# The last norm of a decoder step, done tile by tile inside the block of the value stage

## The chip, the cores and the metric

One core of a Trainium2 chip. The metric is the device time of one execution in microseconds; the median of some runs is given with its lowest and highest. The profile comes from one more execution, recorded by the hardware profiler.

## The reference, cut to what matters

One decoder layer for 512 prompt tokens and 32 sample tokens (8 sequences of 4) of width 1024. Attention gives `h`; then comes a layer of 16,384 one-neuron experts, of which each token uses 128 (8 heads, the best 16 each), and a last norm.

```python
def rmsnorm(x, g):
    x32 = x.astype(jnp.float32)
    y = x32 * lax.rsqrt(jnp.mean(x32 * x32, axis=-1, keepdims=True) + RMS_EPS)
    return (y * g.astype(jnp.float32)).astype(x.dtype)

# in peer(): eidx and g are each token's experts and their weights
hid = jnp.einsum("thkd,td->thk", u_tab[eidx], xt)
a = g * jax.nn.gelu(hid, approximate=False)
return jnp.einsum("thk,thkd->td", a, v_tab[eidx])

# at the end
hp = hp + peer(rmsnorm(hp, g_ffn), ...)
hs = hs + peer(rmsnorm(hs, g_ffn), ...)
y_prompt = rmsnorm(hp, g_final)
y_sample = rmsnorm(hs, g_final)
```

## The kernel before, in words

`h` holds the residual stream in SBUF as five token tiles of 128 partitions by 1024: tile 0 to 3 are the prompt, tile 4 has the 32 samples. The kernel is written engine by engine: each engine has its own list of instructions in an order written by hand, and the engines meet at semaphores. The stages route, gate and value stand in one block (L2173), each as one function per engine, called one after the other; so an engine goes from one stage to the next when its own list comes to it.

The value stage computes the sum over experts in two ways. Prompt tiles 1 to 3 go densely: for each of the 128 expert tiles (128 experts, 512 KB of `v_experts`) a weight matrix `a` (gate times hidden value, experts by 384 tokens) is multiplied with the expert rows. Values and weights are split into a high and a low part, so each product is three matmuls (`mm3`, L226 to L228), 18 for an expert tile: three token tiles, two halves of the width, three products. They add up in PSUM, in `va[0]`, `va[1]`, `va[2]`. SP loads the expert tiles (L2060, four buffers) and, once for every four of them, the hidden values and gates (L1738, L1739); ScalarE rounds the high parts (`vhi` L1755, `ahi` L1763), VectorE makes the weights (L1751) and the low parts (`vlo` L1759, `alo` L1767). Prompt tile 0 and the samples go expert by expert: GpSimd gathers 128 rows at a time by an indirect DMA (L1747, 160 in all), and VectorE adds each, weighted per partition, to `acc0` in PSUM (L2097) or to `acc_s` in SBUF (L2102). `acc0` starts as tile 0 of `h` and goes back to it at the stage's end (L2083); `acc_s` has each sample's sum spread over four partitions, which a matmul with `slot_sum` brings together (L2220). `over_bodies` runs the 128 expert tiles as eight bodies of 16: the first, a loop of six, and the last written out.

At the end of VectorE's list the three dense sums are added to tiles 1 to 3 of `h`, after a wait for the last matmul of all (L2129 to L2131). Then the block ends and a second block (L2214) does the last norm. Its loads, matmuls and instructions begin when every engine has left the first. SP loads the gain `g_final` to all partitions (512 KB, L2258) into a buffer of the gates; PE sums the samples and VectorE adds them to tile 4; ScalarE squares the five tiles with a sum along each row (L2248); VectorE makes the mean plus epsilon of all five at once (L2230); ScalarE takes the root (L2250); VectorE inverts and refines it in five small operations (`rsqrt_refined`, L218 to L222); ScalarE scales each tile into `y` (L2254), VectorE multiplies each by the gain (L2237); SP stores the four prompt tiles with one DMA (2,048 KB, L2260) and the samples with another (128 KB, L2262), and waits for both.

Of the kernel before, what the change touches and what calls it, by code (L numbers as in the profile page):

```python
# [29 lines left out]
ACT = mybir.ActivationFunctionType  # L30
# [39 lines left out]
def build(nc, A, O):  # L70
# [21 lines left out]
    with ctx:  # L92
# [1943 lines left out]
        with ExitStack() as st:  # L2036
# [6 lines left out]
            def over_bodies(eng, step):  # L2043

                step(0, True, False)
                with eng.Fori(0, NB - 2) as j:
                    step(j + 1, False, False)
                step(NB - 1, False, True)

            def value_on_sync(sp):  # L2050
                def body(b, first, last):
                    for q in range(BT // GT):
                        g = b * (BT // GT) + q
                        if not (first and q < 2):
                            sp.wait_ge(xs["alo"], (g - 1) * GT)
                            load_gates(sp, g, q % 2)
                        if not (first and q < 2):
                            for i in range(GT):
                                sp.wait_ge(xs["vlo"], (g - 1) * GT + i + 1)
                                sp.dma_start(vw[:, i], A["v_experts"][g * GT + i]).then_inc(vld[i], 16)  # L2060

                for i in range(2):
                    sp.wait_ge(ge_stored[i], 8 * NK + 16)
                over_bodies(sp, body)

            def value_on_scalar(act):
                act.wait_ge(gs["dot"], SR * ROW)
                nc.scalar.activation(acc0[:], h[:, 0], ACT.Copy).then_inc(xs["init"], 1)

                def body(b, first, last):  # L2070
                    for i in range(BT):
                        m = b * BT + i
                        c = i % GT
                        if first and i < GT:
                            continue
                        act.wait_ge(vld[c], 4 * (m - c) + 16)
                        act.wait_ge(xs["vmm"], m - GT + 1)
                        round_v(act, c)
                        round_a(act, m, c, i // GT % 2)

                over_bodies(act, body)
                act.wait_ge(xs["s0"], SR * SG + 1)
                nc.scalar.activation(h[:, 0], acc0[:], ACT.Copy)  # L2083

            def value_on_vector(dve):
                dve.wait_ge(xs["init"], 1)
                dve.sem_inc(xs["s0"], 1)
                dve.wait_ge(xs["clear"], 1)
# [37 lines left out]
                            rest_of_a(dve, m, c, par)  # L2126

                over_bodies(dve, body)
                dve.wait_ge(xs["vmm"], NK)  # L2129
                for t in range(TDT):  # L2130
                    nc.vector.tensor_tensor(h[:, t + 1], h[:, t + 1], va[t][:].rearrange("p a b -> p (a b)"), ALU.add)  # L2131

            def value_on_gpsimd(pool):
                pool.wait_ge(gs["mm"], NI * N2 + RING)
# [13 lines left out]
            def value_on_tensor(pe):  # L2148
                def body(b, first, last):
                    for i in range(BT):  # L2150
                        m = b * BT + i
                        c = i % GT
                        pe.wait_ge(xs["vlo"], m + 1)
                        pe.wait_ge(xs["alo"], m + 1)
                        start, stop = first and i == 0, last and i == BT - 1
                        for t in range(TDT):
                            cols = slice(t * P, (t + 1) * P)
                            if start and t == 0:
                                pe.wait_ge(gs["ev"], NI * N2 + 2)
                            if start and t == 1:  # L2160
                                pe.wait_ge(gelu_done, NK + 2)
                            if start and t == 2:
                                pe.wait_ge(gs["dot"], SR * ROW)
                            for f in range(2):
                                out = va[t][:, f]
                                half = slice(f * SEQ, (f + 1) * SEQ)
                                ins = mm3(out, ahi[:, c, cols], alo[:, c, cols], vhi[:, c, half], vlo[:, c, half], start, stop)
                        ins.then_inc(xs["vmm"], 1)

                over_bodies(pe, body)  # L2170


        with ExitStack() as st:  # L2173
            block = st.enter_context(nc.Block())

            @block.sync
            def _(sp):
                route_on_sync(sp)
                gate_on_sync(sp)
                value_on_sync(sp)  # L2180

            @block.gpsimd
            def _(pool):
# [4 lines left out]
            @block.scalar  # L2188
            def _(act):
                route_on_scalar(act)  # L2190
                gate_on_scalar(act)
                value_on_scalar(act)

            @block.tensor
            def _(pe):
                route_on_tensor(pe)
                gate_on_tensor(pe)
                value_on_tensor(pe)

            @block.vector  # L2200
            def _(dve):
                route_on_vector(dve)
                gate_on_vector(dve)
                value_on_vector(dve)
        far.close()
        with ExitStack() as st:  # L2206
            y = sb(st, "y", [P, TT, D])
            sq, gf = (x[:].rearrange("p i t -> p (i t)")[:, :D] for x in early_gates)
            ssq = sb(st, "fssq", [P, TT])
            root = sb(st, "froot", [P, TT])  # L2210
            rtmp = sb(st, "frtmp", [P, TT])
            tp = ps(st, "ftp", [P, 2, SEQ])
            s = {n: sem("n_" + n) for n in ("ld", "tr", "sq", "ms", "root", "inv", "scaled", "y", "chain", "sum", "out")}
            block = st.enter_context(nc.Block())  # L2214

            @block.tensor
            def _(pe):
                pe.wait_ge(x2r_spread, 16 * SG)
                for f in range(2):
                    last = nc.tensor.matmul(tp[:NS, f], slot_sum[:], acc_s[:, f * SEQ:(f + 1) * SEQ], start=True, stop=True)  # L2220
                last.then_inc(s["tr"], 1)

            @block.vector
            def _(dve):
                nc.vector.memset(ssq[:], 1.0).then_inc(s["ms"], 1)  # L2225
                dve.wait_ge(s["tr"], 1)
                nc.vector.tensor_tensor(h[:NS, TT - 1], h[:NS, TT - 1], tp[:NS].rearrange("p a n -> p (a n)"),
                                        ALU.add).then_inc(s["sum"], 1)
                dve.wait_ge(s["sq"], TT)
                nc.vector.tensor_scalar(ssq[:], ssq[:], 1.0 / D, EPS, ALU.mult, ALU.add).then_inc(s["ms"], 1)  # L2230
                dve.wait_ge(s["root"], 1)
                rsqrt_refined(dve, ssq[:], root[:], rtmp[:], s["chain"]).then_inc(s["inv"], 1)
                dve.wait_ge(s["ld"], 16)
                for t in range(TT):
                    r = rows(t)
                    dve.wait_ge(s["scaled"], t + 1)  # L2236
                    nc.vector.tensor_tensor(y[:r, t], y[:r, t], gf[:r], ALU.mult).then_inc(s["y"], 1)  # L2237

            @block.scalar
            def _(act):  # L2240
                act.wait_ge(s["ms"], 1)
                for t in range(TT):
                    r = rows(t)
                    if t == TT - 1:
                        act.wait_ge(s["sum"], 1)
                    if t:
                        act.wait_ge(s["sq"], t)  # L2247
                    nc.scalar.activation(sq[:r], h[:r, t], ACT.Square, accum_out=ssq[:r, t:t + 1]).then_inc(s["sq"], 1)  # L2248
                act.wait_ge(s["ms"], 2)
                nc.scalar.activation(root[:], ssq[:], ACT.Sqrt).then_inc(s["root"], 1)  # L2250
                act.wait_ge(s["inv"], 1)
                for t in range(TT):
                    r = rows(t)
                    nc.scalar.activation(y[:r, t], h[:r, t], ACT.Copy, scale=ssq[:r, t:t + 1]).then_inc(s["scaled"], 1)  # L2254

            @block.sync
            def _(sp):
                sp.dma_start(gf, A["g_final"].broadcast_to([P, D])).then_inc(s["ld"], 16)  # L2258
                sp.wait_ge(s["y"], TT - 1)
                sp.dma_start(O["y_prompt"].rearrange("(t p) d -> p t d", p=P), y[:, 0:TT - 1]).then_inc(s["out"], 16)  # L2260
                sp.wait_ge(s["y"], TT)
                sp.dma_start(O["y_sample"], y[:NS, TT - 1]).then_inc(s["out"], 16)  # L2262
                sp.wait_ge(s["out"], 32)
        value.close()
        query.close()
        tables.close()
# [108 lines left out]
```

## Time and profile before

| | |
|---|---|
| median of 3 runs | 1844.42 us (1844.13 to 1845.44) |
| profiled execution | 1850.88 us, of which its span 1849.3 |
| PE busy | 1706.3 us (92% of the span) |
| VectorE busy | 1399.3 us (76%) |
| ScalarE busy | 776.1 us (42%) |
| GpSimd busy | 583.9 us (32%) |
| moved by DMA | 470.82 MB, 255 GB/s over the span |

Times in the rows are microseconds from the start of the span. PE is TensorE's matmuls, PEld its weight loads, DVE is VectorE, ACT is ScalarE, POOL is GpSimd, SP is SyncE; SPq marks a DMA that SP issues. Matmuls overlap: one begins before the one before it is recorded as ended. A busy time is an average over stages with different limits; the page says of the last stage only that DMA engines, PE and VectorE are all near full there. The profiled execution took longer than the runs, so differences, not totals, are carried from one to the other.

### The profile page before, as it was taken

What the parts mean: (1) busy time and instruction counts of PE and PEld (TensorE: products, weight loads), DVE (VectorE), ACT (ScalarE), POOL (GpSimd) and SP (SyncE); (2) the same over time, 40 slices, a digit from 0 to 9 for tenths busy, and PEclk for the clock granted to TensorE, in tenths of its full rate; (3) what the DMA queues carried; (4) which work ended last, traced back from release to release, by engine and by line L of the source; (5) the groups of instructions that cost most, each with busy time, mean ns of one, the idle gap of its engine ahead of it and who ended that gap; (6) DMA issues with size and microseconds to landing.
All of it is one profiled execution on the core that took longest, in us unless ns stands there. A gap on an engine that the chain in (4) does not pass through costs nothing. (4 is left out here: it accounts for less than half of the span.)

```text
span 1849.3 us, 30271 instructions
## 1 busy us (share of the span) xinstructions
PE 1706.3 (92%) x9914; PEld 1499.0 (81%) x9914; DVE 1399.3 (76%) x3172; ACT 776.1 (42%) x1195; POOL 583.9 (32%) x515
## 2 busy tenths in 40 slices
PE   5997898689799999998998999996999999999995
PEld 3997743339699999998998999996888888888883
DVE  3234247624459999979997999997888999989895
ACT  3222034311343443336775777773333333333334
POOL 0010180000245453464423333433433333333330
PEclk9998899899799999999998999998999999999997
DMA  3342361153334332349998999999999999999992
GB/s 113 98 166 104 99 215 52 61 185 132 88 115 148 107 141 80 132 164 370 400 357 297 392 361 354 414 385 349 382 382 383 383 386 382 381 380 385 381 381 96
DMA packets 195215, 470.82 MB, mean 255 GB/s; under 512 B 17922, under 2 KB 100482, under 8 KB 192558
## 3 DMA queue, kind: packets, MB, share of 16 engines
q1 hardware_dynamic: 124014, 240.30, 37.0%
q0 software_dynamic: 50944, 178.96, 25.6%
q10 hardware_dynamic: 20160, 50.34, 7.0%
q8 instruction: 52, 0.85, 0.2%
q14 instruction: 45, 0.37, 0.1%
HBM read 411.97 MB, written 61.32 MB: 256 GB/s over the span
## 5 line engine op out<-in xcount | busy, mean ns | idle before, releaser
L226 PE MATMUL hp<-mid_hi,uhi 128*128 128x384 f32 x1024 | 359.8, 351 | 31.4 <-DVE ulo L1889 26.4
L227 PE MATMUL hp<-mid_lo,uhi 128*128 128x384 f32 x1024 | 348.7, 341 | 0.0
L228 PE MATMUL hp<-mid_hi,ulo 128*128 128x384 f32 x1024 | 347.2, 339 | 0.0
L226 PE MATMUL va<-vhi,ahi 128*128 128x512 f32 x768 | 299.3, 390 | 0.4 <-DVE alo L1767 0.4
L228 PE MATMUL va<-vhi,alo 128*128 128x512 f32 x768 | 298.8, 389 | 0.0
L227 PE MATMUL va<-vlo,ahi 128*128 128x512 f32 x768 | 298.8, 389 | 0.0
L1747 POOL DMA_INDIRECT gathered<-in_v_experts,idx_row x160 | 187.0, 1169 | 337.0 <-DVEq L2100 282.2
L226 PEld LDWEIGHTS hp<-mid_hi,uhi 128*128 128x128 f32 x1024 | 195.7, 191 | 38.5 <-DVE ulo L1889 30.5
L1321 ACT ACTIVATE uhi<-uw 128x1024 fp32r<-128x1024 f32 x128 | 135.7, 1060 | 167.4 <-PE hp L228 115.8
L1755 ACT ACTIVATE vhi<-vw 128x1024 fp32r<-128x1024 f32 x128 | 134.8, 1053 | 155.5 <-DMA vw<-in_v_experts 149.0
L228 PEld LDWEIGHTS hp<-mid_hi,ulo 128*128 128x128 f32 x1024 | 195.8, 191 | 0.0
L227 PEld LDWEIGHTS hp<-mid_lo,uhi 128*128 128x128 f32 x1024 | 195.7, 191 | 0.0
L226 PEld LDWEIGHTS va<-vhi,ahi 128*128 128x128 f32 x768 | 144.2, 188 | 32.2 <-issue 2.4
L1759 DVE TENSOR_TENSOR vlo<-vw,vhi 128x1024 fp32r<-128x1024 f32 x128 | 155.9, 1220 | 18.4 <-ACT vhi L1755 18.2
L228 PEld LDWEIGHTS va<-vhi,alo 128*128 128x128 f32 x768 | 144.2, 188 | 29.9
L227 PEld LDWEIGHTS va<-vlo,ahi 128*128 128x128 f32 x768 | 144.2, 188 | 29.7
L1325 POOL TENSOR_TENSOR ulo<-uw,uhi 128x1024 fp32r<-128x1024 f32 x49 | 123.5, 2521 | 139.9 <-ACT uhi L1321 139.8
L2097 DVE SCALAR_TENSOR_TENSOR acc<-gathered,crow,acc 128x1024 f32<-128x1024 f32 x128 | 164.1, 1282 | 0.7 <-DVE acc L2097 0.7
L1387 POOL DMA_INDIRECT gathered<-in_u_rows,idx_row x96 | 98.6, 1027 | 179.5 <-DVE hrow L1407 120.3
L1980 ACT ACTIVATE gst<-ggp 128x512 f32<-128x512 f32 x96 | 107.9, 1128 | 39.7 <-PE ggp L1809 39.4
L1407 DVE CUSTOM_DVE_ANT_0 gathered<-gathered,x2p 128x1024 f32<-128x1024 f32 x96 | 114.1, 1211 | 12.0 <-DMA gathered<-in_u_rows,idx_row 12.0
L1865 DVE TENSOR_SCALAR og<-iota,chunkT 128x128 f32<-128x128 f32 x384 | 122.9, 362 | 0.0
(333 smaller groups left out, 3401.9 us busy)
## 6 DMA issues: line engine op xcount, KB each, us to landing
uw<-in_u_experts SPq DMA_DIRECT2D x128, 512.0 KB, 5.9
vw<-in_v_experts SPq DMA_DIRECT2D x128, 512.0 KB, 10.7
hidden_values<-gelu_out ACTq DMA_DIRECT2D x128, 192.0 KB, 5.3
gate_matrix<-gst ACTq DMA_DIRECT2D x12, 2048.0 KB, 11.2
hd<-hidden_values SPq DMA_DIRECT2D x16, 768.0 KB, 9.2
gt<-gate_matrix SPq DMA_DIRECT2D x16, 768.0 KB, 14.5
uw<-hidden_values SPq DMA_DIRECT2D x16, 768.0 KB, 9.1
uw<-gate_matrix SPq DMA_DIRECT2D x16, 768.0 KB, 14.4
```

The costliest lines, as they stand in the source:

```text
L226: nc.tensor.matmul(out, a_hi, b_hi, start=first, stop=False)
L227: nc.tensor.matmul(out, a_hi, b_lo, start=False, stop=False)
L228: return nc.tensor.matmul(out, a_lo, b_hi, start=False, stop=last)
L1321: nc.scalar.activation(uhi[:, i], uw[:, r], ACT.Copy).then_inc(u_hi, 1)
L1325: nc.gpsimd.tensor_tensor(ulo[:, i], uw[:, r], uhi[:, i].bitcast(F32), ALU.subtract).then_inc(u_lo, 1)
L1407: nc.vector.tensor_tensor_reduce(out=buffers[to], in0=buffers[to], in1=x2p[:, b // SG], scale=1.0, scalar=0.0, op0=ALU.mult, op1=ALU.add, ...
L1747: nc.gpsimd.indirect_dma_start(gb[:, b], None, v_table, bass.IndirectOffsetOnAxis(ap=idx_row[:, slot, b:b + 1], axis=0)).then_inc(row_land ...
L1755: nc.scalar.activation(vhi[:, c], vw[:, c], ACT.Copy).then_inc(xs["vhi"], 1)
L1759: nc.vector.tensor_tensor(vlo[:, c], vw[:, c], vhi[:, c].bitcast(F32), ALU.subtract).then_inc(xs["vlo"], 1)
L1865: last = nc.vector.tensor_scalar(og[:, i % RING, k], iota[:], col(0), col(2), ALU.is_equal, ALU.mult)
L1980: nc.scalar.activation(gst[:, u, :, 4 * r:4 * r + 4].rearrange("p i t -> p t i"), gp[i % 2][:], ACT.Copy).then_inc(gs["ev"], 1)
L2097: nc.vector.scalar_tensor_tensor(acc0[:], gb[:, c], crow[:, q, c:c + 1], acc0[:], ALU.mult, ALU.add).then_inc(xs["s0"], 1)
```

## The change

The second block goes. The norm's steps become functions of each engine that run after that engine's value stage, in the same block.

On PE a semaphore `tile` rises in the last pass after each of the three token tiles; the matmul with `slot_sum` follows the value matmuls and writes into `acc0` once that is copied out. On VectorE the residual sums are added tile by tile behind that semaphore. Mean, root and inverse are made in three groups (tiles 0 to 2, tile 3, tile 4) instead of one. Tiles 1 to 4 get both factors, the inverse root per row and the gain, in one pass in place (`scalar_tensor_tensor`); tile 0 gets the gain on VectorE before and the inverse root on ScalarE. A root of the set-up values stands ahead of the squares. Each tile is stored by its own DMA, from `h`, in the order 1, 0, 3, 2, 4. The gain has a buffer of its own and is loaded at the head of SP's value stage; `sq` and the small tiles are new, `y` is gone.

```diff
--- before.py
+++ after.py
@@ -2047,6 +2047,95 @@
                     step(j + 1, False, False)
                 step(NB - 1, False, True)
 
+            ns = {n: sem("n_" + n) for n in ("ld", "set", "tile", "sample", "first", "sum", "sq", "mean", "root", "inv", "y", "chain", "out", "gain", "y0")}
+            ssq, root, rtmp = (sb(st, "f" + n, [P, TT]) for n in ("ssq", "root", "rtmp"))
+            gf = sb(st, "fgain", [P, D])
+            sq = sb(st, "fsq", [P, D])
+            steps = ((0, TT - 2), (TT - 2, TT - 1), (TT - 1, TT))
+
+            def sum_samples(pe):
+                pe.wait_ge(x2r_spread, 16 * SG)
+                pe.wait_ge(ns["first"], 1)
+                pe.wait_ge(xs["s1"], SR + 1)
+                for f in range(2):
+                    ins = nc.tensor.matmul(acc0[:NS, f * SEQ:(f + 1) * SEQ], slot_sum[:], acc_s[:, f * SEQ:(f + 1) * SEQ], start=True, stop=True)
+                ins.then_inc(ns["sample"], 1)
+
+            def final_on_vector(dve):
+                def add(t, source):
+                    nc.vector.tensor_tensor(h[:rows(t), t], h[:rows(t), t], source, ALU.add).then_inc(ns["sum"], 1)
+
+                def mean(g):
+                    a, b = steps[g]
+                    dve.wait_ge(ns["sq"], b)
+                    nc.vector.tensor_scalar(ssq[:, a:b], ssq[:, a:b], 1.0 / D, EPS, ALU.mult, ALU.add).then_inc(ns["mean"], 1)
+
+                def invert(g):
+                    a, b = steps[g]
+                    dve.wait_ge(ns["root"], g + 2)
+                    rsqrt_refined(dve, ssq[:, a:b], root[:, a:b], rtmp[:, a:b], ns["chain"], 4 * g).then_inc(ns["inv"], 1)
+
+                def scale(t, g):
+                    r = rows(t)
+                    dve.wait_ge(ns["inv"], g + 1)
+                    nc.vector.scalar_tensor_tensor(h[:r, t], h[:r, t], ssq[:r, t:t + 1], gf[:r], ALU.mult, ALU.mult).then_inc(ns["y"], 1)
+
+                dve.wait_ge(ns["ld"], 16)
+                dve.wait_ge(ns["sq"], 1)
+                nc.vector.tensor_tensor(h[:, 0], h[:, 0], gf[:], ALU.mult).then_inc(ns["gain"], 1)
+                for t in range(TDT):
+                    dve.wait_ge(ns["tile"], t + 1)
+                    add(t + 1, va[t][:].rearrange("p a b -> p (a b)"))
+                mean(0)
+                invert(0)
+                scale(1, 0)
+                mean(1)
+                dve.wait_ge(ns["sample"], 1)
+                add(TT - 1, acc0[:NS])
+                invert(1)
+                scale(3, 1)
+                mean(2)
+                scale(2, 0)
+                invert(2)
+                scale(4, 2)
+
+            def final_on_scalar(act):
+                def square(t):
+                    if t:
+                        act.wait_ge(ns["sum"], t)
+                        act.wait_ge(ns["sq"], t)
+                    nc.scalar.activation(sq[:rows(t)], h[:rows(t), t], ACT.Square, accum_out=ssq[:rows(t), t:t + 1]).then_inc(ns["sq"], 1)
+
+                def square_root(g):
+                    a, b = steps[g]
+                    act.wait_ge(ns["mean"], g + 1)
+                    nc.scalar.activation(root[:, a:b], ssq[:, a:b], ACT.Sqrt).then_inc(ns["root"], 1)
+
+                act.wait_ge(xs["s0"], SR * SG + 1)
+                nc.scalar.activation(h[:, 0], acc0[:], ACT.Copy).then_inc(ns["first"], 1)
+                act.wait_ge(ns["set"], 1)
+                nc.scalar.activation(root[:], ssq[:], ACT.Sqrt).then_inc(ns["root"], 1)
+                act.wait_ge(ns["first"], 1)
+                act.wait_ge(ns["root"], 1)
+                square(0)
+                square(1)
+                square(2)
+                square_root(0)
+                square(3)
+                square_root(1)
+                act.wait_ge(ns["gain"], 1)
+                act.wait_ge(ns["inv"], 1)
+                nc.scalar.activation(h[:, 0], h[:, 0], ACT.Copy, scale=ssq[:, 0:1]).then_inc(ns["y0"], 1)
+                square(4)
+                square_root(2)
+
+            def final_on_sync(sp):
+                for t, ready, n in ((1, "y", 1), (0, "y0", 1), (3, "y", 2), (2, "y", 3), (4, "y", 4)):
+                    sp.wait_ge(ns[ready], n)
+                    to = O["y_sample"] if t == TT - 1 else O["y_prompt"][t * P:(t + 1) * P]
+                    sp.dma_start(to, h[:rows(t), t]).then_inc(ns["out"], 16)
+                sp.wait_ge(ns["out"], 16 * TT)
+
             def value_on_sync(sp):
                 def body(b, first, last):
                     for q in range(BT // GT):
@@ -2061,6 +2150,7 @@
 
                 for i in range(2):
                     sp.wait_ge(ge_stored[i], 8 * NK + 16)
+                sp.dma_start(gf[:], A["g_final"].broadcast_to([P, D])).then_inc(ns["ld"], 16)
                 over_bodies(sp, body)
 
             def value_on_scalar(act):
@@ -2079,10 +2169,9 @@
                         round_a(act, m, c, i // GT % 2)
 
                 over_bodies(act, body)
-                act.wait_ge(xs["s0"], SR * SG + 1)
-                nc.scalar.activation(h[:, 0], acc0[:], ACT.Copy)
 
             def value_on_vector(dve):
+                nc.vector.memset(ssq[:], 1.0).then_inc(ns["set"], 1)
                 dve.wait_ge(xs["init"], 1)
                 dve.sem_inc(xs["s0"], 1)
                 dve.wait_ge(xs["clear"], 1)
@@ -2126,9 +2215,6 @@
                             rest_of_a(dve, m, c, par)
 
                 over_bodies(dve, body)
-                dve.wait_ge(xs["vmm"], NK)
-                for t in range(TDT):
-                    nc.vector.tensor_tensor(h[:, t + 1], h[:, t + 1], va[t][:].rearrange("p a b -> p (a b)"), ALU.add)
 
             def value_on_gpsimd(pool):
                 pool.wait_ge(gs["mm"], NI * N2 + RING)
@@ -2165,7 +2251,10 @@
                                 out = va[t][:, f]
                                 half = slice(f * SEQ, (f + 1) * SEQ)
                                 ins = mm3(out, ahi[:, c, cols], alo[:, c, cols], vhi[:, c, half], vlo[:, c, half], start, stop)
-                        ins.then_inc(xs["vmm"], 1)
+                            if stop:
+                                ins.then_inc(ns["tile"], 1)
+                        if not stop:
+                            ins.then_inc(xs["vmm"], 1)
 
                 over_bodies(pe, body)
 
@@ -2178,6 +2267,7 @@
                 route_on_sync(sp)
                 gate_on_sync(sp)
                 value_on_sync(sp)
+                final_on_sync(sp)
 
             @block.gpsimd
             def _(pool):
@@ -2190,77 +2280,22 @@
                 route_on_scalar(act)
                 gate_on_scalar(act)
                 value_on_scalar(act)
+                final_on_scalar(act)
 
             @block.tensor
             def _(pe):
                 route_on_tensor(pe)
                 gate_on_tensor(pe)
                 value_on_tensor(pe)
+                sum_samples(pe)
 
             @block.vector
             def _(dve):
                 route_on_vector(dve)
                 gate_on_vector(dve)
                 value_on_vector(dve)
+                final_on_vector(dve)
         far.close()
-        with ExitStack() as st:
-            y = sb(st, "y", [P, TT, D])
-            tp = ps(st, "ftp", [P, 2, SEQ])
-            block = st.enter_context(nc.Block())
...
         value.close()
         query.close()
         tables.close()
```

## Rows read from the trace of the kernel before

**Rows 1.** Windows: length, busy of PE, PEld, DVE, ACT, POOL, clock, DMA share, GB/s.
```profile
1300.00:1823.45 523.45, 523.07 (x2303) 431.33 (x2301) 469.61 (x572) 188.95 (x251) 179.38 (x155) 1.00 1.02 371
...
1827.00:1830.00 3.00, 2.75 (x4) 0.52 (x4) 0.06 (x1) 2.56 (x5) 0.00 (x0) 0.55 0.51 165
...
1843.00:1844.00 1.00, 0.00 (x0) 0.00 (x0) 0.00 (x0) 0.00 (x0) 0.00 (x0) 0.50 0.98 401
```

**Rows 2.** Groups by line, value stage: count, busy us, mean ns, idle before.
```profile
L2102 DVE SCALAR_TENSOR_TENSOR acc_s<-gathered,crow,acc_s 128x1024 f32<-128x1024 f32 x32 | 41.1, 1285 | 4.8 <-DVE acc L2097 4.3
...
L226 PEld LDWEIGHTS va<-vhi,ahi 128*128 128x128 f32 x762 | 143.0, 188 | 32.0 <-issue 2.4
...
L1755 ACT ACTIVATE vhi<-vw 128x1024 fp32r<-128x1024 f32 x124 | 130.6, 1053 | 152.4 <-DMA vw<-in_v_experts 145.9 <-PE va L228 6.5
```

**Rows 3.** Timeline: start, length, instruction [idle before]; gate loads, one late tile.
```profile
1305.74 0.37 SPq L1738 DMA_DIRECT2D hd<-hidden_values  x1
...
1786.06 0.38 SPq L1738 DMA_DIRECT2D uw<-hidden_values  x1
...
1786.14 1.06 ACT L1755 ACTIVATE vhi<-vw 128x1024 fp32r<-128x1024 f32 x1 [4.10 <-DMA vw<-in_v_experts]
...
1789.81 0.56 DVE L1767 TENSOR_TENSOR alo<-hd,ahi 128x384 fp32r<-128x384 f32 x1
...
1790.48 0.19 PEld L226 LDWEIGHTS va<-vhi,ahi 128*128 128x128 f32 x1 [0.18 <-issue]
```

**Rows 4.** Timeline of PE at the end; the second row is twelve matmuls later.
```profile
1820.32 0.39 PE L228 MATMUL va<-vhi,alo 128*128 128x512 f32 x1
...
1823.04 0.39 PE L228 MATMUL va<-vhi,alo 128*128 128x512 f32 x1
...
1827.25 3.57 PE L2220 MATMUL ftp<-acc_s,slot_sum 128*32 128x512 f32 x4 [3.83 <-PEq L2173]
```

**Rows 5.** Timeline of DVE at the end.
```profile
1818.08 0.55 DVE L1767 TENSOR_TENSOR alo<-uw,ahi 128x384 fp32r<-128x384 f32 x1
...
1823.46 3.48 DVE L2131 TENSOR_TENSOR h<-h,va 128x1024 f32<-128x1024 f32 x3 [4.83 <-PE va L228]
...
1830.86 1.21 DVE L2227 TENSOR_TENSOR h<-h,ftp 32x1024 f32<-32x1024 f32 x1 [3.51 <-PE ftp L2220]
...
1837.15 5.75 DVE L2237 TENSOR_TENSOR y<-y,gt 128x1024 f32<-128x1024 f32 x5 [1.29 <-ACT y L2254]
```

**Rows 6.** Timeline of ACT at the end.
```profile
1816.45 1.03 ACT L2083 ACTIVATE h<-acc 128x1024 f32<-128x1024 f32 x1 [1.81 <-DVE acc L2097]
...
1827.38 1.06 ACT L2248 ACTIVATE hd<-h 128x1024 f32<-128x1024 f32 x1 [9.90 <-DVE fssq L2225]
...
1828.56 1.06 ACT L2248 ACTIVATE hd<-h 128x1024 f32<-128x1024 f32 x1
...
1833.33 1.28 ACT L2250 ACT_TABLE_LOAD   x1
...
1834.62 0.21 ACT L2250 ACTIVATE froot<-fssq 128x5 f32<-128x5 f32 x1
...
1835.89 5.30 ACT L2254 ACTIVATE y<-h,fssq 128x1024 f32<-128x1024 f32 x5 [1.06 <-DVE fssq L222]
```

**Rows 7.** SP's stores; DMA by kind: count, KB each, median us to landing.
```profile
1841.81 0.39 SPq L2260 DMA_DIRECT2D out_y_prompt<-y  x1
...
1842.93 0.35 SPq L2262 DMA_DIRECT2D out_y_sample<-y  x1
...
out_y_prompt<-y SPq DMA_DIRECT2D x1, 2048.0 KB, 6.7
...
out_y_sample<-y SPq DMA_DIRECT2D x1, 128.0 KB, 6.0
...
sqsum<-in_causal SPq DMA_DIRECT2D x1, 128.0 KB, 2.0
...
out_kfp<-kn POOLq DMA_DIRECT2D x4, 256.0 KB, 2.8
```

More of the change, by code:

```diff
@@ L2204, in _ @@
                 value_on_vector(dve)
+                final_on_vector(dve)
         far.close()
-        with ExitStack() as st:
-            y = sb(st, "y", [P, TT, D])
[L2208 to L2211, printed above, removed]
-            tp = ps(st, "ftp", [P, 2, SEQ])
-            s = {n: sem("n_" + n) for n in ("ld", "tr", "sq", "ms", "root", "inv", "scaled", "y", "chain", "sum", "out")}
-            block = st.enter_context(nc.Block())
[L2216 to L2263, printed above, removed]
```

## The prediction

> **What bounds the kernel now.** I read the chain of waits first: it holds only the last 22 us, the final norm, one instruction after another on ScalarE and VectorE. So I took the end engine by engine from the timeline [rows 4 to 7], and then the stretch before it, since the change also puts a load there [rows 1 to 3].
>
> The value stage, 1300 to 1823.45, is full twice. PE is busy 523.07 of 523.45 us, and the 16 DMA engines have a busy share of 1.02 at 371 GB/s [rows 1]. Which of the two sets the pace? A group of four expert tiles is 72 matmuls. Their spacing is (1823.04 - 1820.32)/12 = 0.227 us [rows 4], so PE alone needs 16.32 us a group. The gate loads on SP, one pair a group, go from 1305.74 to 1786.06 in 29 steps, 16.56 us each [rows 3]. PE therefore loses about 0.24 us a group of a lead that it had at the start, and late in the stage the lead is gone: at 1790.48 PE's weight load waits 0.18 us, just after alo of that tile at 1789.81 + 0.56; two steps back, the vhi rounding at 1786.14 had waited 4.10 us for its DMA [rows 3]. Over the stage such gaps come to 2.4 us on PE's loads, and ScalarE's waits for the expert tiles to 145.9 us [rows 2]. The reader is to see that at the end of the stage DMA, not PE, sets the time, by a hair.
>
> The end: the last value matmul is over at 1823.04 + 0.39 = 1823.43. Three adds follow (3.48 us, to 1826.94), a new block (first work at 1827.21 to 1827.4), five squares 1.18 us apart, a table load of 1.28, the root, the refined inverse, five scalings and five multiplies by the gain, ending at 1842.90 [rows 5, 6]. The prompt's store is issued at 1841.81 and lands after 6.7, the samples' at 1842.93 and lands after 6.0, at 1848.93 [rows 7]; the span ends 0.37 later. From 1823.43 to the end: 25.87 us, nearly all serial.
>
> **The change, part by part.**
>
> *Adds under the matmuls.* In its last pass PE finishes token tile 1 at 1820.32 + 0.39 = 1820.7, tile 2 six matmuls later at 1822.1, tile 3 at 1823.43 [rows 4]. VectorE is free at 1818.63 (alo 1818.08 + 0.55 [rows 5]). What it does first is the gain on tile 0, and that waits for tile 0's square. ScalarE: copy of acc0 ends at 1817.48, then table load 1.28 and a dummy root 0.21, so 1819.0, then the square, 1820.2 [rows 6]. The gain multiply takes 1.15 (5.75 for five [rows 5]): 1821.35. The adds at 1.16 end at 1822.5, 1823.7 and 1824.85, each a little later than its tile; the early gain costs some 0.3 us here and is otherwise covered. Squares of tiles 1 and 2 follow on ScalarE at 1.18: 1823.7 and 1824.95.
>
> *The load of the table* moves from the path (1833.33 to 1834.61 [rows 6]) to beside the matmuls: 1.28 us gone. After the root the scaling copies run without another load, and the root starts 0.01 after the load ends [rows 6]. The Trainium skill, page "ScalarE: Activation LUTs", section "What ACT_TABLE_LOAD costs", puts a drain of about 1380 ns beside the 1283 of the load. The 1283 is this row; no drain is to be seen behind it. By the page the result would be 1.4 us lower than mine; by the row there is nothing more to gain.
>
> *The norm itself, from 1824.95, all on VectorE but one root.* Small operations take 0.17 to 0.21 and 0.03 to hand over; the inverse takes from 1834.83 to 1835.89, 1.06 [rows 6]; the pass with both factors is a SCALAR_TENSOR_TENSOR like that of acc_s, 1.285 [rows 2], say 1.30 with its wait. In the order of the code: mean 0.2 and root 0.25 (1825.4), inverse 1.06 (1826.45), scale tile 1 1.30 (1827.75), mean 0.2, add of samples 1.2 (1829.15), inverse 1.06, scale tile 3 1.30 (1831.5), mean 0.2, scale tile 2 1.30 (1833.0), inverse 1.06, scale samples 1.30: 1835.35. What it waits for is earlier each time: the square of tile 3 is over at 1826.6, tile 0's copy at 1829.25, the samples' square at 1830.45 (added at 1829.15). The sample sums on PE took 3.57 us from 1827.25 [rows 4], at a granted clock of 0.55 between the levels of 1.2 and 2.4 GHz, after an idle stretch [rows 1]. Now they come right behind the value matmuls, so by 1827.0 even at that duration, before VectorE asks at 1827.95. Of the new waits two have work queued behind them: VectorE's for tile 0's square holds the three adds (the 0.3 above, and a microsecond for each by which that square is later), and ScalarE's for the gain and the first inverse holds the samples' square, which is still 1.1 us early.
>
> *The stores.* Five instead of two. The four of prompt tiles go out near 1827.8, 1829.3, 1831.5 and 1833.0, the samples' at 1835.4. The 2,048 KB store took 6.7 us and moved 401 GB/s [rows 1, 7], that is 5.2 of moving and 1.5 fixed. For 128 KB that is 1.8; the 256 KB stores took 2.8, and a load of 128 KB took 2.0 [rows 7]. I take 2.0 (same size; ends 1.8 and 2.8): 1837.4. A tile store issued at 1833.0 needs 1.5 + 1.3 and is over before. With 0.37 to the end of the span: 1837.8, which is 11.5 us earlier than 1849.3.
>
> *The gain's load.* It moves from the end, where nothing waited for it, to the head of the value stage: on SP's queue behind the wait for the stored hidden values and ahead of the gate loads of 1305.74 and all expert tiles [rows 3]. 512 KB at the stage's 371 GB/s are 1.4 us; at the end of the kernel it filled 0.51 of 3 us, 1.5 [rows 1]. If the DMA engines are never idle up to the last stall on PE, all later landings shift by that, and PE has no lead to absorb it: the end shifts by 1.4. If a slack on the way takes it, 0. I choose 1.4 (ends 0 and 1.5), because the stage's DMA share is full from start to end. The issue itself (0.3 on SP) lies inside it. The memset of ssq is 0.06 in a stretch in which VectorE waits. The last pass no longer raises the semaphore that only the adds awaited: 0.
>
> Sum, against the profiled execution (1849.3 + 1.58 around it = 1850.88): -11.5 + 1.4 = -10.1, so 1840.8. That execution is 6.5 us above the median of the runs; the steps lie in the end and in a stage of fixed work, so I take the difference over: 1844.42 - 10.1 = **1834.3 us**.
>
> **Rivals.**
> *The gain's load costs nothing.* For: VectorE is only 469.61 of 523.45 busy [rows 1], and PE's lead is lost late, so something gave. Against: share 1.02. Time: 1844.42 - 11.5 = 1832.9.
> *Stores do not overlap,* each paying its fixed part behind the one before: 2.8 a tile from 1827.8 gives 1839.0 for the fourth, 1840.8 for the samples, 1841.2 the end; 8.1 - 1.4 = 6.7 less than before: 1837.7. Against: the samples' store of before landed 0.4 after the large one, not 1.8 [rows 7]. The Trainium skill, page "DMA: Bandwidth & Descriptors", section "Bandwidth", asks to batch transfers to 1 MiB or more, which speaks for this case and against cutting the store; no row here shows a lone store of 512 KB.
> *The value stage falls into a slower beat (slower).* Its place is the 29 group steps: SP's loads, the row gathers and VectorE's order interlock, and one more load at the head shifts their phase. It decides from 11.5/29 = 0.40 us a group (2.4%); at 0.5 it is 14.5 - 11.5 = +3.0: 1847.4. For: the pace is already DMA's. Against: the bytes of a group are the same and the engines already full.
>
> **How the numbers follow.** Forecast 0.68, load hidden 0.18, stores in line 0.08, slower beat 0.06. A run can tell 0.2% (3.7 us) from no change. The first three are all faster: 0.94; of the last I give 0.04 to slower and 0.02 to no change. The likeliest case alone spans 1833.0 to 1836.0 (store 1.8 to 2.8, load 1.0 to 1.5, 0.5 of small waits). The range 1831.9 to 1837.0 takes in the hidden load and leaves out most of the last two and something below.
>
> **What would show it.** Right: adds of tiles 1 and 2 before the last value matmul; table load near 1817.5 plus the shift; last pass over the samples 12 us after the last matmul; PE's stalls in the value stage 1.4 us more than 2.4; last store landing in about 2 us. Wrong: PE's gaps unchanged (load hidden); the samples' store landing after 4 us or more (stores in line); gate loads on SP over 16.9 us apart (slower beat); a second table load among the squares, or a wait of VectorE for the sample sums, each of which would add to the chain.

## Result and profile after

The changed kernel takes 1829.34 us (median of 6 runs, 1825.79 to 1833.72), the kernel before, run beside it, 1842.52 (6 runs, 1836.75 to 1845.44): a ratio of 0.9935, 95% interval 0.9921 to 0.9949, so by the ratio 12.0 us less (9.4 to 14.6; the two medians are 13.2 apart). The forecast was 10.1 us less, 1834.3, in a range from 1831.9. The direction and most of the sum came out; the time lies 2.6 us below the range.

The profiled execution took 1833.72 us, of which the span 1832.2. Its end, one engine after the other. First PE, whose last value matmul is over at 1818.04 + 0.39 = 1818.43, and which then sums the samples in 1.90 us, against 3.57 in [rows 4]; then ScalarE:

```profile
1818.04 0.39 PE L228 MATMUL va<-vhi,alo 128*128 128x512 f32 x1
1818.36 1.90 PE L2061 MATMUL acc<-acc_s,slot_sum 128*32 128x512 f32 x4
```

```profile
1812.62 1.28 ACT L2117 ACT_TABLE_LOAD   x1
1813.91 0.21 ACT L2117 ACTIVATE froot<-fssq 128x5 f32<-128x5 f32 x1
...
1817.86 1.06 ACT L2107 ACTIVATE fsq<-h 128x1024 f32<-128x1024 f32 x1 [2.50 <-DVE h L2066]
...
1819.11 1.06 ACT L2107 ACTIVATE fsq<-h 128x1024 f32<-128x1024 f32 x1
...
1820.49 0.20 ACT L2112 ACTIVATE froot<-fssq 128x3 f32<-128x3 f32 x1 [0.23 <-DVE fssq L2071]
```

The table load stands beside the matmuls, where [rows 6] had it on the path. VectorE's three adds, some 1.16 us each, begin at 1816.62, so the one of tile 1 is over and the one of tile 2 has begun before the last matmul ends at 1818.43 ([rows 5]: all three behind it). From the mean at 1820.29 on VectorE hardly waits:

```profile
1815.47 1.22 DVE L2085 TENSOR_TENSOR h<-h,fgain 128x1024 f32<-128x1024 f32 x1 [1.72 <-ACT fsq L2107]
1816.62 3.47 DVE L2066 TENSOR_TENSOR h<-h,va 128x1024 f32<-128x1024 f32 x3
1820.29 0.17 DVE L2071 TENSOR_SCALAR fssq<-fssq 128x3 f32<-128x3 f32 x1 [0.20 <-ACT fsq L2107]
...
1821.73 1.28 DVE L2081 SCALAR_TENSOR_TENSOR h<-h,fssq,fgain 128x1024 f32<-128x1024 f32 x1
1822.93 0.15 DVE L2071 TENSOR_SCALAR fssq<-fssq 128x1 f32<-128x1 f32 x1
1823.00 1.20 DVE L2066 TENSOR_TENSOR h<-h,acc 32x1024 f32<-32x1024 f32 x1
...
1825.08 1.29 DVE L2081 SCALAR_TENSOR_TENSOR h<-h,fssq,fgain 128x1024 f32<-128x1024 f32 x1
1826.28 0.15 DVE L2071 TENSOR_SCALAR fssq<-fssq 128x1 f32<-128x1 f32 x1
1826.34 1.28 DVE L2081 SCALAR_TENSOR_TENSOR h<-h,fssq,fgain 128x1024 f32<-128x1024 f32 x1
...
1828.50 1.27 DVE L2081 SCALAR_TENSOR_TENSOR h<-h,fssq,fgain 32x1024 f32<-32x1024 f32 x1
```

The stores, which answer to [rows 7]: the last goes out at 1829.80 and lands 1.9 us later. The second fence has DMAs by kind: count, KB each, median us to landing.

```profile
1823.04 4.94 SPq L2136 DMA_DIRECT2D out_y_prompt<-h  x4
1829.80 0.34 SPq L2136 DMA_DIRECT2D out_y_sample<-h  x1
```

```profile
out_y_prompt<-h SPq DMA_DIRECT2D x4, 512.0 KB, 2.6
...
fgain<-in_g_final SPq DMA_DIRECT2D x1, 512.0 KB, 4.8
...
out_y_sample<-h SPq DMA_DIRECT2D x1, 128.0 KB, 1.9
```

From the last value matmul to the end of the span: 1832.2 - 1818.43 = 13.8 us, against 25.87 before. That is 12.1 us, as much as the whole measured difference. The spans differ by 17.1 us in these two executions; 3.7 of the rest lie ahead of the value stage and 1.3 in it (522.66 instead of 523.98 us from first to last matmul). The first value matmul, in the kernel before and in the changed one:

```profile
1299.45 0.39 PE L226 MATMUL va<-vhi,ahi 128*128 128x512 f32 x1
```

```profile
1295.77 0.39 PE L226 MATMUL va<-vhi,ahi 128*128 128x512 f32 x1
```

Whether these two parts of the rest belong to the change is the first question to the chip.

### The profile page after: what moved, and what is told of

Read it like the earlier page. It is cut to its first block, busy times and chain, and to the rows that moved or that the text cites. A ratio compares the mean times of both kernels' runs of the same rounds, so it can differ in the third digit from the quotient of the medians.

```text
span 1832.2 us, 30280 instructions
## 1 busy us (share of the span) xinstructions
PE 1700.7 (93%) x9914; PEld 1496.8 (82%) x9914; DVE 1401.1 (76%) x3184; ACT 771.0 (42%) x1194; POOL 586.4 (32%) x515
## 4 chain that ended last, share of the span: by engine, by line
DVE 28%; DMA 26%; PE 9%; issue 6%; ACT 3%; DVEq 0%; SPq 0%; ACTq 0%; POOL 0%; POOLq 0%
DMA vw<-in_v_experts 23%; DVE gathered L1407 3%; DVE og L1865 3%; PE hp L226 2%; DVE ulo L1889 2%; PE hp L227 2%; PE hp L228 2%; DVE vlo L1759 2%; ACT vhi L1755 2%; PE ggp L1809 2%; DVE vw L1407 2%; DMA gathered<-in_u_rows,idx_row 1%; DVE eq L1672 1%; DVE sc L1624 1%; DVE X L1631 1%
## 5 line engine op out<-in xcount | busy, mean ns | idle before, releaser
L1407 DVE CUSTOM_DVE_ANT_0 gathered<-gathered,x2p 128x1024 f32<-128x1024 f32 x96 | 114.1, 1210 | 11.3 <-DMA gathered<-in_u_rows,idx_row 11.3
```

What stands on the lines that cost most here:

```text
L1407: nc.vector.tensor_tensor_reduce(out=buffers[to], in0=buffers[to], in1=x2p[:, b // SG], scale=1.0, scalar=0.0, op0=ALU.mult, op1=ALU.add, ...
```

## Experiments

A measure used throughout: PE's **lead**, the time from the end of alo for an expert tile to PE's first matmul on it. Tile 8 is the first with values loaded in the value stage's own loop, tile 124 opens the last group of four.

**Both kernels once more.** No edit.

> The kernel before once more, for its trace: is its value stage always paced at 16.56 us a group, with PE's lead over alo used up some 90 expert tiles in? If the pace is the kernel's own: lead gone again, PE's loads waiting about 2.4 us, first to last value matmul 524.0 us. If it is that one execution's: another lead curve, 522.7 us (128 tiles of 4.08) if the lead lasts. In both cases 25.9 us from the last value matmul to the end of the span. The first value matmul at 1299.5 if the 3.7 us ahead of the value stage come from the change, anywhere within some us if they are spread of the executions.

> The changed kernel once more, with more rounds: a ratio to the kernel before of 0.9935 (0.992 to 0.995), 13.8 us from the last value matmul to the end in the trace, and about 522.7 us from the first to the last value matmul if PE's lead lasts as it did (0.06 us left at tile 124); up to 524 if the lead runs out.

The kernel before took 1840.88 us in this execution; its end took 25.87 us again. But its value stage lost nothing: 522.42 us from the first value matmul to the end of the last, and no wait of PE's loads where [rows 2] had 2.4 us.

```profile
1291.01 0.39 PE L226 MATMUL va<-vhi,ahi 128*128 128x512 f32 x1
...
1813.04 0.39 PE L228 MATMUL va<-vhi,alo 128*128 128x512 f32 x1
```

alo and PE at tiles 8 and 124:

```profile
1319.79 0.56 DVE L1767 TENSOR_TENSOR alo<-hd,ahi 128x384 fp32r<-128x384 f32 x1
...
1323.66 0.39 PE L226 MATMUL va<-vhi,ahi 128*128 128x512 f32 x1
...
1793.81 0.56 DVE L1767 TENSOR_TENSOR alo<-uw,ahi 128x384 fp32r<-128x384 f32 x1
...
1796.94 0.39 PE L226 MATMUL va<-vhi,ahi 128*128 128x512 f32 x1
```

The lead is 1323.66 - 1320.35 = 3.3 us at tile 8 and 1796.94 - 1794.37 = 2.6 at tile 124. In the execution behind the prediction it had started alike (3.4 at tile 8) and was gone at tile 92. So the lost lead was that execution's. The first value matmul came at 1291.01, 8.4 us earlier than in the other execution of the same kernel; over all eleven traces of this study it lies between 1287.8 and 1299.5, in kernels whose instructions ahead of it are the same but for one small memset. The 3.7 us ahead of the value stage are within that spread.

The changed kernel gave 1828.91 us (5 runs), ratio 0.9932 (0.9919 to 0.9946), an end of 13.7 us and 523.11 us of value stage: the lead ran out at tile 96, and PE's loads waited 1.5 us in all; in the first execution of the changed kernel they waited 0.4.

**The gain loaded late.**

```diff
-                sp.dma_start(gf[:], A["g_final"].broadcast_to([P, D])).then_inc(ns["ld"], 16)
                 over_bodies(sp, body)
+                sp.dma_start(gf[:], A["g_final"].broadcast_to([P, D])).then_inc(ns["ld"], 16)
```

> The changed kernel with the gain's load issued behind the last expert tile's load instead of at the head of the value stage. Theory A (my prediction's step: the load at the head delays the end of the stage by 1.4 us): 1.4 us faster than the changed kernel, ratio to it 0.9992. Theory B (the load is paid out of PE's lead over alo, which just lasts): no difference in time, but in the trace a lead of 3.4 to 3.9 us at tiles 8 to 12 instead of 1.7 to 2.0, and 1.5 us more of it left at tile 124.

1829.75 us, ratio to the kernel before 0.9936 (0.9922 to 0.9950): no difference to the changed kernel that the runs can tell. The lead tells. First the changed kernel, then this one, at tiles 8 and 124:

```profile
1326.13 0.56 DVE L1767 TENSOR_TENSOR alo<-hd,ahi 128x384 fp32r<-128x384 f32 x1
...
1328.43 0.39 PE L226 MATMUL va<-vhi,ahi 128*128 128x512 f32 x1
...
1801.14 0.56 DVE L1767 TENSOR_TENSOR alo<-uw,ahi 128x384 fp32r<-128x384 f32 x1
...
1801.90 0.42 PE L226 MATMUL va<-vhi,ahi 128*128 128x512 f32 x1
```

```profile
1324.93 0.56 DVE L1767 TENSOR_TENSOR alo<-hd,ahi 128x384 fp32r<-128x384 f32 x1
...
1328.87 0.39 PE L226 MATMUL va<-vhi,ahi 128*128 128x512 f32 x1
...
1799.58 0.56 DVE L1767 TENSOR_TENSOR alo<-uw,ahi 128x384 fp32r<-128x384 f32 x1
...
1802.15 0.39 PE L226 MATMUL va<-vhi,ahi 128*128 128x512 f32 x1
```

With the load at the head 1328.43 - 1326.69 = 1.7 us at tile 8, with the load late 3.4; at tile 124 0.2 and 2.0. Against this execution the load takes 1.6 us of the lead at once. Over all traces the lead at tile 8 is 1.7 in both executions of the changed kernel, and 2.5 to 3.4 (mean 3.1) in the seven executions, of the kernel before and of the five with the load late, that have no such load there: 0.7 to 1.7, on the mean 1.4. What reaches the value stage is the part by which the lead runs short: 522.66 and 523.11 us with the load at its head, 522.4 in all five executions with the load late, so 0.2 and 0.7. That is theory B's mechanism.

But the lead is also worth something behind the stage, which neither theory had: with the load late the end takes 13.07 us instead of 13.75. alo of the last tile is over earlier against PE, so the square and the gain of tile 0 no longer hold the adds: the first add now waits for PE, and the mean follows the last matmul (over at 1818.63) by 1.17 us instead of 1.86.

```profile
1818.24 0.39 PE L228 MATMUL va<-vhi,alo 128*128 128x512 f32 x1
```

```profile
1815.95 3.94 DVE L2066 TENSOR_TENSOR h<-h,va 128x1024 f32<-128x1024 f32 x3 [0.81 <-PE va L228]
1819.80 0.16 DVE L2071 TENSOR_SCALAR fssq<-fssq 128x3 f32<-128x3 f32 x1
```

It is the lead and not the load itself: the next two experiments keep the load at the head, have 2.7 and 6.8 us of lead at tile 124, and their ends take 13.0 us too. From the first value matmul to the end of the span it is 535.5 us here (1831.7 - 1296.21), 536.4 and 536.8 in the changed kernel: 0.9 to 1.4 in all, which is near A's size, on another path. This is two executions against one, and the runs' intervals of 2.6 us to either side can't confirm it.

**Four more loads at the head.**

```diff
                 sp.dma_start(gf[:], A["g_final"].broadcast_to([P, D])).then_inc(ns["ld"], 16)
+                for i in range(4):
+                    sp.dma_start(spare_dram[i], A["g_final"].broadcast_to([P, D])).then_inc(ns["more"], 16)
```

> The changed kernel with four more loads of the gain (2.1 MB, 5.4 to 6.1 us of the DMA engines) behind the first, into a spare buffer in DRAM. If DMA is at its limit all through the stage: the end is later by these 5.4 to 6.1 us less the 0.06 of lead that was left, so 5 to 6 us slower than the changed kernel. If the ring of loads can catch up (VectorE alone needs 15.7 us a group, PE 16.3): 0 to 2 us slower, with PE waiting early in the stage and its lead growing again.

1841.12 us, ratio to the kernel before 1.0008 (0.9997 to 1.0019), 12 us more than the changed kernel: twice what the dearer theory gave. From the first value matmul to the end of the span the trace shows 9.7 us more (546.3 against 536.4 and 536.8); for the other 2.5 no trace shows a place. PE waits once, at tile 8 (PE's loads by what they waited for: us, times, longest), and its clock falls from 2.4 to 1.2 GHz in the gap (windows as in [rows 1]):

```profile
PEld va L227 <- issue: 9.4, 1, 9.4
```

```profile
1326.00:1330.00 4.00, 0.00 (x0) 0.00 (x0) 0.56 (x1) 1.02 (x2) 0.00 (x0) 0.55 1.05 399
...
1334.00:1338.00 4.00, 4.00 (x14) 3.16 (x13) 3.85 (x5) 1.96 (x4) 1.62 (x2) 0.67 1.12 346
```

Against the end of PE's tile 7 alo of tile 8 came some 9 us late, where in the changed kernel it was 1.7 early. By this estimate a copy from DRAM to DRAM costs the stream 2.7 us for each 512 KB, where the load into SBUF cost 0.7 to 1.7; that size I had wrong. Behind the gap the loads did get ahead again, as the second theory had it: from nothing at tile 8 the lead was 2.5 us at tile 12, some 1.6 of it because PE took 17.97 us instead of 16.32 for this group, the first part of it at the lower clock, then 3.3 at tile 20, and it fell slowly to 2.7 at tile 124.

```profile
1348.20 0.56 DVE L1768 TENSOR_TENSOR alo<-uw,ahi 128x384 fp32r<-128x384 f32 x1
```

```profile
1351.31 0.39 PE L227 MATMUL va<-vhi,ahi 128*128 128x512 f32 x1
```

But PE itself has no reserve, so nothing of its delay was made up: here a load beyond the lead cost the whole excess.

**Fewer bytes.** From the third group on, one of twelve parts of each gate load:

```diff
-                            load_gates(sp, g, q % 2)
+                            sp.dma_start(hd[q % 2], ...).then_inc(gld[q % 2], 16)
+                            sp.dma_start(gt[q % 2][:, 0]..., gate_dram[0, ...]...).then_inc(gld[q % 2], 16)
```

> The changed kernel (gain loaded at the head) with only one of twelve parts of each gate load from the third group on, so the products are of leftover gates; the bytes of a group fall from 6.29 to 5.57 MB. If the DMA engines set the beat of the loads at 16.3 to 16.5 us a group: they now need 14.6 to 14.8, VectorE's 15.7 is next, so PE's lead over alo grows by 0.6 us a group, from 1.7 at tile 8 to 8 or more, until ScalarE waits for PE to free its buffers. If the beat comes from the order of waits and not from bytes: the lead stays at 1 to 3 us.

ScalarE's waits (us, times, longest):

```profile
ACT vhi L1755 <- PE va L228: 206.7, 110, 2.9
...
ACT vhi L1755 <- DMA vw<-in_v_experts: 1.5, 1, 1.5
```

The lead was 3.4 at tile 8, where I had taken 1.7 (the smaller gate load already comes ahead of this group), grew by 0.4 to 0.8 a group to 6.5 at tile 28 and stayed below 6.9 at the head of every later group: ScalarE now waits for PE to free the buffers (206.7 us), not for the expert tiles (1.5 us, against 150.3 in the changed kernel). So bytes set the beat of the loads (or the number of their pieces, which fell with them; no run separates the two), at a pace that is all but PE's own, 16.32 us a group.

**The parts of the end.** Three kernels, each the one with the gain loaded late (end 13.07 us) with one part undone; each is one execution, and only its trace is read.

```diff
                 act.wait_ge(ns["set"], 1)
-                nc.scalar.activation(root[:], ssq[:], ACT.Sqrt).then_inc(ns["root"], 1)
                 act.wait_ge(ns["first"], 1)
-                act.wait_ge(ns["root"], 1)
```

> The changed kernel with the gain loaded late, and without the dummy root ahead of the squares. With the gain loaded late the end takes 13.07 us from the last value matmul. My step: the table load of 1.28 us stands on the path, behind the second square and partly beside the mean, so 1.0 us more: 14.1. If a switch also costs a drain of 1.38 us: 2.4 more, 15.5. If the squares hide it: 13.1.

14.06 us from 1810.54 (last value matmul) to 1824.6. The load follows the second square and the root follows it without a gap:

```profile
1811.64 1.28 ACT L2112 ACT_TABLE_LOAD   x1
1812.93 0.20 ACT L2112 ACTIVATE froot<-fssq 128x3 f32<-128x3 f32 x1
```

So 1.0 us, as expected. The Trainium skill ("ScalarE: Activation LUTs", "What ACT_TABLE_LOAD costs") gives 1283 ns for the load and about 1380 of drain. The first is this row; the second would have made it 2.4 us and is not there. The 1.0 us hold where the lead lasts. In the changed kernel the early load and its root, 1812.62 to 1814.12, stand in the chain through tile 0's square that holds the adds by 0.7 us, so there they gain only some 0.3 by estimate; no run shows that.

```diff
-                    dve.wait_ge(ns["tile"], t + 1)
+                    dve.wait_ge(ns["tile"], TDT)
```

> The changed kernel with the gain loaded late, and all three adds waiting for the last value matmul. My step: the adds are over 3.5 instead of 1.2 us after the last matmul, so 2.3 us more: 15.4. If the end is set by ScalarE's squares or by the stores instead: 13.1 to 14.

15.58 us: 2.5 more. The adds wait for the last matmul, over at 1815.32:

```profile
1815.36 3.48 DVE L2066 TENSOR_TENSOR h<-h,va 128x1024 f32<-128x1024 f32 x3 [4.04 <-PE va L228]
```

```diff
-                for t, ready, n in (...): ...   # five stores
+                sp.wait_ge(ns["y0"], 1)
+                sp.wait_ge(ns["y"], 3)
+                sp.dma_start(O["y_prompt"].rearrange("(t p) d -> p t d", p=P), h[:, 0:TT - 1]).then_inc(ns["out"], 16)
+                sp.wait_ge(ns["y"], 4)
+                sp.dma_start(O["y_sample"], h[:NS, TT - 1]).then_inc(ns["out"], 16)
```

> The changed kernel with the gain loaded late, the four prompt tiles stored by one DMA once all are done, the samples by another. My step: the 2,048 KB store goes out with the last prompt tile, 8.5 us behind the last matmul, and lands 6.7 later, so 15.6 us from the last matmul to the end, 2.5 more than 13.07. If the samples' store ends last anyway: 13.1 to 13.5.

16.16 us: 3.1 more, 0.6 over the expectation; the prompt's store goes out 8.7 us behind the last matmul (1822.13 - 1813.43) and lands 6.7 later, and the samples' store, issued at 1824.24 behind it, takes 5.0 instead of 2.0 and lands last, at 1829.2:

```profile
1822.13 0.39 SPq L2135 DMA_DIRECT2D out_y_prompt<-h  x1
1824.24 0.35 SPq L2137 DMA_DIRECT2D out_y_sample<-h  x1
```

The single stores of 512 KB land in 2.6 to 2.7 us each (medians). At the end of this kernel the wait for the last byte decides, and cutting the store took 3 us off it. The rule to batch transfers to 1 MiB or more (the Trainium skill, "DMA: Bandwidth & Descriptors", "Bandwidth") is about bytes per second, and no run here tests that.

The three parts, undone one at a time, come to 6.6 of the 12.8 us between 25.87 and 13.07. The rest (one pass instead of two for both factors, no end of a block in between, the sample sums right behind the matmuls) has no experiment of its own.

**A version.** The gain late, tile 3 and the samples in one group:

```diff
-            steps = ((0, TT - 2), (TT - 2, TT - 1), (TT - 1, TT))
+            steps = ((0, TT - 2), (TT - 2, TT))
...
                 mean(0)
+                dve.wait_ge(ns["sample"], 1)
+                add(TT - 1, acc0[:NS])
                 invert(0)
                 scale(1, 0)
                 mean(1)
+                scale(2, 0)
                 invert(1)
                 scale(3, 1)
+                scale(4, 1)
```

(the old places of these calls, and `mean(2)` and `invert(2)`, go; ScalarE squares the samples ahead of tile 0's scaling, and tile 2 is stored before tile 3).

> A version for the chip: the changed kernel with the gain loaded late, and the norm in two groups (tiles 0 to 2; tile 3 with the samples) instead of three, the samples added before the first inverse. One inverse of 0.95, one mean and one root fewer on VectorE's chain, some waiting for the sample sums added: 12.3 to 12.4 us from the last value matmul to the end, against 13.07 with three groups and 13.75 in the changed kernel. In time 1.4 us less than the changed kernel at most, which the runs can hardly tell: ratio to the kernel before 0.992 to 0.993. If the wait for the sample sums eats the gain: 13.1.

1828.20 us (6 runs), ratio to the kernel before 0.9929 (0.9915 to 0.9944): not to be told from the changed kernel by time. The end takes 12.76 us, 1.0 less than the changed kernel's and 0.4 more than expected, because the last stores now come close together and the samples' lands after 2.4 instead of 1.9 to 2.0 us:

```profile
1818.25 3.79 SPq L2133 DMA_DIRECT2D out_y_prompt<-h  x4
1822.89 0.34 SPq L2133 DMA_DIRECT2D out_y_sample<-h  x1
```

```profile
out_y_sample<-h SPq DMA_DIRECT2D x1, 128.0 KB, 2.4
```

## Why the prediction was wrong

**Adds under the matmuls: right.** The adds of tiles 1 and 2 began before the last matmul; undoing it cost 2.5 us.

**Table load: right.** 1.28 us off the path, 1.0 of it felt when it is put back where the lead lasts; no second load among the squares.

**The norm itself: right in order, 0.6 us too long.** I had 11.9 us from the last matmul to the end of the last pass (1823.43 to 1835.35); it took 11.3 (1818.43 to 1829.77). It began 0.3 later than I had it (mean at +1.86 instead of +1.52), as the adds hung on tile 0's square and gain. Then each term was smaller: I took whole durations, but VectorE's instructions overlap. The pass with both factors lasts 1.28 and the next begins 1.20 after it; a mean costs the chain 0.07 instead of 0.2; an inverse 0.95 to 1.00 instead of 1.06. The sample sums never made VectorE wait.

**The stores: right.** They overlap; the last landed in 1.9 us (2.0 forecast). The rival that they go one by one is out.

**The gain's load: the step that failed.** I wrote that PE has no lead to absorb it, so that the value stage ends 1.4 us later than before. The delay of the loads was about as sized (0.7 to 1.7 us of lead at tile 8). But the stage took 522.66 and 523.11 us, where I had 523.98 + 1.4 = 525.4, and the sign I named, 1.4 us more of waiting on PE's loads than the 2.4 of before, failed: they waited 0.4 and 1.5. I had read the lead of one execution, in which it ran out, as the kernel's; in the second trace of the kernel before 2.6 us of it were left, and in the changed kernel it lasts to tile 96 or further. The 0.24 us a group that I had it lose were too many: the 29 steps between SP's gate loads begin with one of 19.50, and from alo of tile 8 to alo of tile 124 a group took 16.48 us in that execution and 16.35 in the second, against PE's 16.32. The term measured 0.2 to 0.7 instead of 1.4, and the base of 523.98 was itself 1.6 above an undisturbed stage. What the load does cost in all, 0.9 to 1.4 us against loading it late, comes by 0.7 from the end of the kernel, through a path I had only as the 0.3 us of the early gain. The rival that the load costs nothing came nearer in sum (-11.5) for half the right reason: the lead took it, not a slack of the DMA engines.

**The sum and the level.** Measured are 12.0 us less; I had 10.1: by the traces 0.6 from the end, the rest from the stage. This makes 1.9 of the 5.0 us between 1834.3 and 1829.34, and 1844.42 - 12.0 = 1832.4 would have been inside the range. The interval of 9.4 to 14.6 holds 10.1 as well, so these 1.9 rest on the traces and not on the times. The other 3.1, the larger part, are the level. Of them 1.9 are the base of 1844.42 in the last line of the sum: the three runs that I started from were on the high side. The median became 1842.52 with three more, 15 later runs gave 1840.0 (1837.26 to 1845.81) and 11 others 1841.64 (1838.93 to 1844.84). From 1842.52 the same steps give 1832.4 and a range from 1830.0. The last 1.2 are the 13.2 us between the two medians against the 12.0 of the ratio, which is spread of the runs. The range should have taken in the spread of the executions ahead of the value stage, of which one trace shows nothing.

**Slower beat: didn't come.** The gate loads stayed at 16.37 us a group from the fifth on, against 16.51 before.

Open is what made the first execution lose its lead (16.51 us a group, where the nine others with all loads kept to 16.32 to 16.38), and why executions, over all these kernels, differ by up to 12 us ahead of the value stage.

## What to carry to other kernels

Work at a kernel's serial end is worth its full length: sum it as starts of one instruction to starts of the next, not as durations. A transfer put in front of a stage that runs at the edge of its bandwidth costs what exceeds the consumer's lead, and what that lead is worth behind the stage (0.7 us here); measure the lead (producer's end to consumer's start) at the stage's head and at its last group, in more than one execution. At the end of a kernel cut the last store so that only a small piece remains behind the last instruction.

## What the runs showed that I had not expected

Copies of a broadcast row from DRAM to DRAM took 2.7 us of the load stream for each 512 KB by the estimate above, the same row into SBUF 0.7 to 1.7. After a gap of 9.4 us PE's granted clock stood at 0.50 to 0.55, and at a mean of 0.67 from 1334 to 1338, just after it resumed; the value stage was 1.4 us longer than the gap alone explains (533.24 - 522.42 - 9.4). With a lead of 2.0, 2.7 and 6.8 us at tile 124 the end of the kernel took 13.0 to 13.1 us, with 0.2 (both executions of the changed kernel) 13.7 to 13.8.
